# The last stage of a decoder kernel: TensorE sums the residual and the gathered expert rows of all eight token tiles in PSUM, and VectorE is left with the normalisation

**Profiler page.** The page is one execution under the profiler, slowest core; times in us unless marked ns, Lnnn a source line. Parts: engine busy times, 40 slices in busy tenths (PEclk is TensorE's granted clock), DMA queues, the critical chain, the costliest instruction groups (busy, mean ns, idle before and its releaser), DMA issues. The chain is left out here.

```text
span 2544.5 us, 39082 instructions
## 1 busy us (share of the span) xinstructions
PE 2454.2 (96%) x16599; PEld 1321.9 (52%) x16599; DVE 1222.1 (48%) x1993; ACT 571.3 (22%) x951; POOL 98.6 (4%) x98
## 2 busy tenths in 40 slices
PE   9999999999999999989999999999998999999996
PEld 5644556454565454744447966544455444443442
DVE  4655666666666667645685444365435210111103
ACT  3332323232323223111112264221000000000002
POOL 1000100000000000000000000000000000000002
PEclk9999999999999999999999999999998999999998
DMA  4111212121212121121435533352444899999997
GB/s 152 50 38 39 65 48 69 48 68 48 69 44 72 45 69 47 43 81 63 152 89 185 212 116 96 96 184 87 140 165 174 330 406 427 427 428 384 428 427 293
DMA packets 215196, 407.24 MB, mean 160 GB/s; under 512 B 65011, under 2 KB 166893, under 8 KB 202733
## 3 DMA queue, kind: packets, MB, share of 16 engines
q1 hardware_dynamic: 187008, 334.33, 36.2%
q10 hardware_dynamic: 22396, 49.94, 5.3%
q0 software_dynamic: 5616, 20.45, 2.1%
HBM read 329.60 MB, written 68.78 MB: 157 GB/s over the span
## 5 line engine op out<-in xcount | busy, mean ns | idle before, releaser
L3190 PE MATMUL own_pp<-moe_ring,own_xT 128*128 128x512 f32 (+1 forms) x608 | 242.5, 599 | 2.6 <-DVE own_xT L3327 2.6
L3359 DVE COPY own_hidT<-own_pp 128x512 f32<-128x512 f32 x23 | 15.9, 691 | 291.8 <-PE own_pp L3199 291.8
L3190 PEld LDWEIGHTS own_pp<-moe_ring,own_xT 128*128 128x128 f32 (+1 forms) x608 | 94.7, 173 | 112.7 <-issue 109.0
L3213 PE MATMUL own_pp<-moe_ring,own_hidT 128*64 128x512 f32 (+1 forms) x384 | 127.1, 595 | 0.8 <-DVE own_hidT L3359 0.8
L734 PE MATMUL rwkv_pp<-mix_hT,rwkv_side_raw 128*128 128x512 f32 x240 | 118.7, 630 | 7.9 <-DMA rwkv_side_raw<-w_in 4.1
L2941 PE MATMUL out_pp<-moe_ring,mix_hT 128*128 128x512 f32 x256 | 114.4, 597 | 3.3 <-DVEq L171 3.3
L663 PE MATMUL rwkv_pp<-mix_hT,rwkv_wt_kv 128*128 128x512 f32 x256 | 113.3, 595 | 0.0
L734 PE MATMUL rwkv_pp<-rwkv_TS,rwkv_side_sum 128*128 128x512 f32 x240 | 109.9, 601 | 1.7 <-ACT rwkv_TT L1247 1.7
L734 PE MATMUL rwkv_pp<-rwkv_TS,rwkv_side_raw 128*128 128x512 f32 x240 | 110.6, 604 | 0.8
L1666 DVE TENSOR_TENSOR rwkv_Sf<-rwkv_pp,rwkv_LY 128x64 f32<-128x64 f32 x128 | 28.7, 224 | 162.1 <-PE rwkv_pp L1011 162.1
L2293 PE MATMUL attn_pp<-att_yC,attn_wp 128*128 128x512 f32 x224 | 100.7, 597 | 0.0
(11 more groups left out here) (480 smaller groups left out, 4463.7 us busy)
## 6 DMA issues: line engine op xcount, KB each, us to landing
moe_ring<-moe_w SPq DMA_DIRECT2D x54, 2048.0 KB, 25.8
mix_yAB<-moe_w SPq DMA_DIRECT2D x18, 2048.0 KB, 25.6
mix_hT<-moe_w SPq DMA_DIRECT2D x16, 2048.0 KB, 26.6
rwkv_side_raw<-w_in SPq DMA_DIRECT2D x20, 1024.0 KB, 5.4
s_y<-mix_yAB SPq DMA_DIRECT2D x24, 512.0 KB, 11.6
moe_ring<-moe_w ACTq DMA_DIRECT2D x6, 2048.0 KB, 9.0
s_y<-own_yo ACTq DMA_DIRECT2D x23, 512.0 KB, 10.2
rwkv_wt_kv<-w_in SPq DMA_DIRECT2D x16, 512.0 KB, 4.3
```

Of the source, the lines that this page charges most:

```text
L3190: mm = pe.matmul(pp[at, bank, :], xT[n % 2][:, kt, at], weights(w, n, h)[0][:, kt, :], start=kt == 0, stop=kt == KT - 1)
L3213: mm = pe.matmul(pp[at, 6 + c, :], hidT[:, j, at], weights("w2", n, h)[0][:, j, c * HALF:(c + 1) * HALF], start=j == 0, stop=j == FF // P - 1)
L3359: dve.tensor_copy(hidT[:, :, :].rearrange("p k s -> p (k s)"), pp[:, 4, :]).then_inc(hidT_s, 1)
```

**Timings so far.**

| what | value |
|---|---|
| median of 3 runs | 2545.6 us (2542.11 to 2547.77) |
| profiled execution, its own time | 2546.34 us |
| its span | 2544.5 us |
| granted TensorE clock, mean | 0.986 of full |
| PE / DVE / ACT / POOL busy | 2454.2 / 1222.1 / 571.3 / 98.6 us |

**Reference program.**

```
x = x + merged @ w_out[l]
x = x + hierarchical_moe(rms_norm(x, norm_ffn[l]), ...)   # per token: w0 * expert_a(h) + w1 * expert_b(h)
return rms_norm(x, norm_final)                            # x / sqrt(mean(x*x) + 1e-6) * gain
```

**Patch.** The set of tiles that TensorE sums becomes all eight, and VectorE's `add` is gone. Tile t and tile t + 4 share a pair of PSUM banks, `2 * (t % 4)`. So the residual of a tile from 4 on (`begin(t)`) is written only when VectorE has scaled tile t - 4 out of these banks (`scaled`). TensorE's order is: the residuals of tiles 0 to 3; then for t = 0 to 7 the gathered rows of tile t (`complete(t)`), with begin(4), begin(5), begin(6), begin(7) after complete(2), (3), (4), (5). There are 16 diagonals in place of eight. ScalarE and VectorE read every tile's sum from PSUM.

```diff
-        diag = [[spare[:, j, i * P:(i + 1) * P] for j in range(2)] for i in range(len(PE_TILES))]
+        diag = [[spare[:, j, t * P:(t + 1) * P] for j in range(2)] for t in range(NT)]
...
-            return 2 * PE_TILES.index(t)
+            return 2 * (t % 4)
...
-            pe.wait_ge(x2_in, 16)
-            for t in PE_TILES:
+            def begin(t):
+                if t >= 4:
+                    pe.wait_ge(scaled, t - 3)
                 for h in range(2):
                     pe.matmul(pp[:, summed_bank(t) + h, :], ident[:, :], x2[:, t, h * HALF:(h + 1) * HALF], start=True, stop=False)
-            pe.wait_ge(spread, 2 * len(PE_TILES))
-            for i, t in enumerate(PE_TILES):
+
+            def complete(t):
                 pe.wait_ge(y_in[t], 32)
                 for h in range(2):
                     for j in range(2):
-                        mm = pe.matmul(pp[:, summed_bank(t) + h, :], diag[i][j], gathered[t][j][:, h * HALF:(h + 1) * HALF],
+                        mm = pe.matmul(pp[:, summed_bank(t) + h, :], diag[t][j], gathered[t][j][:, h * HALF:(h + 1) * HALF],
                                        start=False, stop=j == 1)
                 mm.then_inc(summed, 1)
+
+            pe.wait_ge(x2_in, 16)
+            pe.wait_ge(spread, 2 * NT)
+            for t in range(4):
+                begin(t)
+            for t in range(NT):
+                complete(t)
+                if 2 <= t < NT - 2:
+                    begin(t + 2)
...
-                if t in PE_TILES:
-                    act.wait_ge(summed, PE_TILES.index(t) + 1)
-                else:
-                    act.wait_ge(added, 2 * (t - sum(i < t for i in PE_TILES)) + 2)
+                act.wait_ge(summed, t + 1)
                 if t:
                     act.wait_ge(squares, t)
-                total = bank2(summed_bank(t)) if t in PE_TILES else x2[:, t, :]
-                act.activation(junk, total, ACT.Square, accum_out=st[:, t, 0:1]).then_inc(squares, 1)
+                act.activation(junk, bank2(summed_bank(t)), ACT.Square, accum_out=st[:, t, 0:1]).then_inc(squares, 1)
...
-            for i, t in enumerate(PE_TILES):
+            for t in range(NT):
                 for j in range(2):
-                    dve.tensor_scalar(diag[i][j], ident[:, :], wts[:, j, t:t + 1], None, ALU.mult).then_inc(spread, 1)
+                    dve.tensor_scalar(diag[t][j], ident[:, :], wts[:, j, t:t + 1], None, ALU.mult).then_inc(spread, 1)
...
-            def add(t):
-                n = 2 * (t - sum(i < t for i in PE_TILES))
-                dve.wait_ge(y_in[t], 32)
-                for j in range(2):
-                    dve.scalar_tensor_tensor(out=x2[:, t, :], in0=gathered[t][j], scalar=wts[:, j, t:t + 1], in1=x2[:, t, :],
-                                             op0=ALU.mult, op1=ALU.add).then_inc(added, 1)
-                    dve.wait_ge(added, n + j + 1)
-
...
-            dve.wait_ge(x2_in, 16)
             dve.wait_ge(nf_in, 16)
-            done = 0
             for t in range(NT):
-                if t not in PE_TILES:
-                    add(t)
-                    while done < t:
-                        normalise(done)
-                        done += 1
-            for t in range(done, NT):
                 normalise(t)
```

More of the change, by code:

```diff
@@ L74 @@
 GAIN_SLOT = 9
-PE_TILES = (0, 2, 4, 6)
 def unit_order():
@@ L3068, in phase_experts @@
         Q = k.steps("more_pool", ["ix"], 2)
-        nf_in, spread, summed, added, squares, mean, roots, rstd, scaled, stored = (
-            k.sem(f"last_{n}") for n in ("nf_in", "spread", "summed", "added", "squares", "mean", "roots", "rstd", "scaled", "stored"))
+        nf_in, spread, summed, squares, mean, roots, rstd, scaled, stored = (
+            k.sem(f"last_{n}") for n in ("nf_in", "spread", "summed", "squares", "mean", "roots", "rstd", "scaled", "stored"))
         y_in = [k.sem(f"last_y{t}") for t in range(NT)]
@@ L3392, in normalise @@
                 dve.wait_ge(rstd, t + 1)
-                total = bank2(summed_bank(t)) if t in PE_TILES else x2[:, t, :]
-                dve.scalar_tensor_tensor(out=x2[:, t, :], in0=total, scalar=st[:, t, 3:4], in1=gain, op0=ALU.mult, op1=ALU.mult).then_inc(scaled, 1)
-            dve.wait_ge(x2_in, 16)
+                dve.scalar_tensor_tensor(out=x2[:, t, :], in0=bank2(summed_bank(t)), scalar=st[:, t, 3:4], in1=gain, op0=ALU.mult, op1=ALU.mult).then_inc(scaled, 1)
             dve.wait_ge(nf_in, 16)
-            done = 0
             for t in range(NT):
-                if t not in PE_TILES:
-                    add(t)
-                    while done < t:
-                        normalise(done)
-                        done += 1
-            for t in range(done, NT):
                 normalise(t)
```

**Outcome.** New time over old: 1.0037, so close to no change.

The changed kernel took 2554.48 us (median of five, 2550.54 to 2558.38), the kernel before 2545.6 us (five, 2542.11 to 2547.77): a ratio of 1.0037, 95% interval 1.0026 to 1.0048. It is slower by 8.9 us; 2554.8 us was forecast.

The account below looks back on a forecast made before the run. VectorE bounds the end before, TensorE after the change: last sum 2547.6, plus 3.15 normalisation and 3.0 store, gives span 2553.7, 9.2 us more. Added to the median 2545.6 that is 2554.8 us, range about 2551 to 2559.

Parts of the forecast that it names:

- TensorE, four more tiles: TensorE's final stage: 9.60 us for 16 residual records, then 80 records at 0.4287 us, ending at 2547.6.
- No wait for data, none for banks: TensorE in the final stage waits neither for gathers nor for reused PSUM banks: cost 0, 2.5 us spare at begin(4).
- VectorE's adds give nothing back: Final stage: three pairs of adds (7.5 us) leave the chain, but VectorE now waits for TensorE, so no gain.
- The first rival: VectorE stays the bound in the final stage and the adds' 7.5 us are saved: time about 2538, chance 0.03.
- After the last sum: Tile 7's square on ScalarE and normalisation on VectorE take 3.15 us, then its store adds 3.0 us.
- The diagonals: Eight more at the experts' phase start take VectorE 1.66 us, hidden by 9.90 us idle: 0 on the path.
- The restart gap: Rival: TensorE's 4.79 us gap before the residuals closes and its clock stays up: time 2547.3, chance 0.03.
- The clock among the banks: Rival: waits between groups drop TensorE to 1.2 GHz from the first bank reuse: 23.7 us more, chance 0.03.
- Where the chain lay before: In the kernel before, the chain lies on TensorE until tile 0's sum at 2516.7, then on VectorE to 2541.50.
- the fourth rival: Late normalisation holds up bank reuse: four begins cost up to 3.15 us each, span up to 2566, chance 0.03.

Follow-up runs that it names:

- six tiles: The kernel before with tiles 5 and 7 also summed on TensorE: 2543.37 us, ratio 0.9998.
- the two orders: The changed kernel with the residuals of tiles 4 to 7 written one tile later, 2553.55 us, or one tile earlier, 2551.94 us.
- five and six tiles: The kernel before with tile 7 also summed on TensorE, 2541.06 us, and with tiles 5 and 7, 2543.37 us.
- The spare matmuls: Seven unread matmuls in TensorE's idle gap before the residuals: changed kernel 2551.88 us, kernel before 2543.07, kernel before with tile 7 moved too 2541.28.

**Why the prediction was right, point by point.**

- **TensorE, four more tiles.** Forecast: 9.60 us for the first 16 records and 80 records of 0.4287 us, 44.1 us from first start to last end. Measured: 9.46 us, and 2545.16 - 2501.21 = 43.95. The size of the term is shown three times over: by one gathered row in place of two (32 records fewer), by six tiles (24 fewer, 10.1 us where the step gives 10.3) and by the stage itself.
- **No wait for data, none for banks.** Shown by the gapless timeline, and by the two orders: one with more slack costs the same, one with less shows its 0.81 us.
- **VectorE's adds give nothing back.** Shown by five and six tiles: one pair is worth its 2.5 us while VectorE is the bound, and the second is lost as TensorE takes over the chain. The first rival (VectorE stays the bound, 2538 us) read half of this rightly, and would have held for one tile.
- **After the last sum,** 3.15 us forecast: VectorE ends at 2548.25 and the sum at 2545.16, 3.09. The store took 3.05.
- **The diagonals** were hidden; the idle time behind them is 8.30 us long.
- **The restart gap** did not close (6.33 us idle against 5.86). The spare matmuls add that it is time in which TensorE can do other work.
- **The clock among the banks.** It did not fall: 1.00 from 2521 to 2545 with the change. The Trainium skill (page "TensorE: Matmul & The Clock Gate", section "A second HAM failure mode: psum-queue depth-cycling") tells of frequent short pauses between groups of matmuls that made the clock go up and down. The change has no such pauses, and the kernel with earlier residuals has one, of 0.81 us, across which the clock stayed at 1.00; so the rule itself is not tested here.
- **Where the chain lay before.** The prediction put it on VectorE from 2516.7 on. Up to 2519.37 it is ScalarE's square, table load and root of tile 0, and VectorE's part begins at 2519.40. The sum does not use this.
- **Small misses.** The stores were said to be 3.4 us apart for the first three tiles. The scalings that they follow start at 2517.16, 2521.53 and 2523.34, so 4.37 and 1.81 us apart, because tile 1's square began late (see the last section); then come 4.75, three times 5.15 and 3.44. TensorE's busy time on the page rose by 17.5 us, not by about 20: in the stage it is 20.2 more (43.95 against 9.76 + 10.46 + 3.70 less 0.16 of overlap), and the rest differs ahead of it. VectorE's fell by 7.7 us, not 8.7; from 2499 on it is 9.7 less, the diagonals are 1.6 more, and the rest differs ahead of the stage. ScalarE was said to wait for TensorE eight times; the trace puts five of its waits down to TensorE, files two elsewhere ("issue" for tile 0, "remote" for tile 1), and for tile 2 shows none, since ScalarE was still busy with tile 1. Two slips in the working change nothing: the start without the gap is 2503.50 - 4.79 = 2498.71, not 2498.73, and the step at which the first rival would win is 0.312 us when the last record's own length is taken off, not 0.316.
- **How much of the agreement is luck.** The stage is 50.1 us where the sum gives 2553.7 - 2503.50 = 50.2; that is the mechanism. In the profiled execution the stage started 2.3 us earlier than the sum took it to, so its span of 2551.3 lies 2.4 us under the forecast 2553.7. The five times run from 2550.54 to 2558.38, so that the median comes within 0.3 us of the forecast is luck; a miss of 2 us would have said the same.

**What to carry to other kernels.**

An engine that is idle at the end of a stage can take work, but the idle time has to be counted in that engine's own records. Here a tile cost TensorE 5.1 us and saved VectorE 2.5. With 13 us idle on TensorE, one tile made the stage 2.5 us shorter, two made it 1.0 us shorter, and four made it 9.1 us longer. The point where the two engines end together could be worked out from the step between records and the length of a pair of adds. Read the step from start to start for this, not the busy time. And where an engine sits idle ahead of such a stage, look at the clock of its first rows: 2.5 us of the stage hung on it here, and spare matmuls in the gap took them away; in the three profiled executions the way from the last expert matmul to the first residual was at most 0.13 us longer than without them (5.90 against 5.77). Whether the whole kernel gets faster by it is not shown.

**What the runs showed that was not expected.**

- **ScalarE begins some squares late.** With the change, the sum of tile 1 is done at 2517.70 (2510.67 + 15 x 0.4287 + 0.60), but its square starts 2.06 us later, and nothing else was queued on ScalarE:

```profile
2516.73 0.20 ACT L3322 ACTIVATE own_st<-own_st 128x1 f32<-128x1 f32 x1
2519.76 1.02 ACT L3320 ACTIVATE mix_yAB<-own_pp 128x1024 f32<-128x1024 f32 x1 [2.84 <-remote]
```

  In the change with spare matmuls it is tile 2, 3.5 us late (its sum is at 2518.93), and tile 1, 1.2 us late (2515.50, square at 2516.73):

```profile
2522.41 1.02 ACT L3322 ACTIVATE mix_yAB<-own_pp 128x1024 f32<-128x1024 f32 x1 [4.14 <-remote]
```

  With one gathered row in place of two it is tile 3, 1.7 us late (its sum is at 2519.74):

```profile
2521.48 1.02 ACT L3319 ACTIVATE mix_yAB<-own_pp 128x1024 f32<-128x1024 f32 x1 [3.39 <-remote]
```

  With later residuals tile 1 was prompt (sum at 2518.14, square at 2518.18) and tile 2 was 0.9 us late (2521.57, 2522.49); with earlier residuals none was late. What holds ScalarE up stays open; all the late ones fall in the time when gathers were still on their way. The slack of the banks covered it: with the change, tile 1 was scaled at 2522.81 (2521.53 + 1.28) and its bank was wanted at 2526.12. Tile 0 was scaled 2.5 us before its bank was wanted; a delay of 3.5 us there would have made TensorE wait, so the fourth rival had less against it than the prediction thought.
- **The idle 6 us cost different amounts.** The first 16 records took 9.60, 9.69 and 9.75 us with four, five and six tiles on TensorE, 9.46 with the change, and 8.57, 8.61 and 8.53 in the three kernels made from the change without spare matmuls. The idle times ahead were 5.86, 5.77, 5.90, 6.33, 5.95, 5.93 and 6.00 us, so their length doesn't order them. The stage of one execution is uncertain by this 1.2 us.
- **Pauses of 1.40 and 2.92 us did not lower the clock.** In the kernel before with spare matmuls, TensorE paused so long for gathers and the granted clock was 1.00 in the windows of both:

```profile
2518.00:2525.00 7.00, 3.70 (x8) 1.44 (x8) 6.32 (x9) 2.45 (x6) 2.32 (x3) 1.00 1.02 399
2525.00:2529.00 4.00, 3.70 (x8) 1.44 (x8) 3.32 (x8) 1.78 (x5) 0.00 (x0) 1.00 1.02 416
```
